# The per-layer gate projection in Strassen's scheme, three of its four weight units by seven products

### Which function is being tuned?

```python
for i in range(DEPTH):                       # DEPTH = 2, x is [1, 512, 1024]
    ...
    x = x + hierarchical_moe(rmsnorm(x, g_ffn[i]), ...)
    ple_gate = jax.nn.sigmoid(rmsnorm(x, g_ple[i]) @ w_ple_gate[i])   # w_ple_gate[i] is 1024 x 1024
    x = x + (p[i] @ w_ple[i]) * ple_gate
return rmsnorm(x, g_final)                   # then the second block begins
```

### What does the change do?

The first unit of each layer's gate stays plain, but its two tiles are now made together, k step by k step. The other three are laid out in quarters and multiplied in Strassen's scheme: VectorE makes four input sums, GpSimd three weight sums of each unit in separate storage and one in place, and each pair of tiles is combined from its products. The norm's sum moves from within the third tile to ahead of the sixth of the first such unit's seven products. In the last layer, the squares of the last four tiles come behind the last additions. GpSimd's weight sums for these units stand ahead of those for the next matrix. Plain units no longer take a turn of the two sets of weight-sum storage.

```diff
-    return u + cut(w_a, 512) + cut(w_b, 512) + output_units(w_o) + cut(w_ple, 1024) + cut(w_ple_gate, 256)
+    return u + cut(w_a, 512) + cut(w_b, 512) + output_units(w_o) + cut(w_ple, 1024) + [unit_of(w_ple_gate, 0, D, 0, 256)] \
+        + [quartered(w_ple_gate, 0, D, 256 * n) for n in range(1, 4)]
...
+def squares_after(n):
+
+    return ((0, 1), (2, 3), (), (4, 5, 6, 7))[n]
...
+        def gate_blocks():
+
+            t = [sum_tiles(BIGF[:, (4 + i) * D:(5 + i) * D], 4) for i in range(4)]
+            return {"B11": HP[:, 0:4, 0:NH], "B12": HP[:, 0:4, NH:S], "B21": HP[:, 4:8, 0:NH], "B22": HP[:, 4:8, NH:S],
+                    "T1": t[0], "T2": t[1], "T3": t[2], "T4": t[3]}
...
-            def late_sum():
-
-                pe.wait_ge(Q["sq_used"], now.next("sq_used", KD))
-                pe.matmul(PS[:, 6, :], ONES, ACC, start=True, stop=True)\
-                    .then_inc(Q["late_sum"], now.inc("late_sum"))
...
-            def new_item(units, token=False):
-
-                n = st["generic"] = st.get("generic", -1) + (not token)
+            def new_item(units, token=False, plain=False):
+
+                n = st["generic"] = st.get("generic", -1) + (not token and not plain)
                 u = len(at["items"])
                 at["items"].append({"units": units, "token": token, "set": n % 2,
                                     "before": None if token else last_of_set[n % 2]})
-                if not token:
+                if not token and not plain:
                     last_of_set[n % 2] = u
...
-            def new_group(first=None):
+            def new_group(first=None, behind=0):
 
                 g = len(at["groups"])
                 at["groups"].append({"set": 1 - at["groups"][-1]["set"] if first is None else first})
-                n = g if first is not None else g - 1
+                n = g - behind if first is not None else g - 1
...
-            def quartered_unit(t0, first=None, hook=lambda name: None, src=HT):
+            def quartered_unit(t0, first=None, hook=lambda name: None, src=HT, blocks=None):
 
                 w = unit()
                 u = new_item([st["unit"]])
                 g = new_group(first)
-                b = input_blocks(src)
+                b = blocks or input_blocks(src)
...
-                    u, g = new_item([st["unit"]]), new_group(None if i else 0)
+                    u, g = new_item([st["unit"]], plain=i == 0), new_group(None if i else 0, 1 - f)
...
+            def layer_gate(L):
+
+                t0 = next_sums(4)
+                w = unit().rearrange("p (k c) -> p k c", k=KD)
+                t = now.count("lin_ready")
+                for k in range(KD):
+                    pe.wait_ge(Q["raw_ready"], now.next("raw_ready", (2, 0)[k] if k < 2 else 1))
+                    tiles = [pe.matmul(PS[:, (t + m) % 2, :], w[:, k, m * P:(m + 1) * P], HP[:, k, :], start=k == 0,
+                                       stop=k == KD - 1) for m in range(2)]
+                for mm in tiles:
+                    mm.then_inc(Q["lin_ready"], now.inc("lin_ready"))
+                unit_used("lin_ready")
+                at[f"gate{L}"] = (len(at["items"]), len(at["groups"]))
+
+                def gate_sum(name):
+                    if name == "P7":
+                        norm_sum(KD)
+                quartered_unit(t0, 1, gate_sum, blocks=gate_blocks())
+                drained("lin_ready")
+                drained("gate_ready")
+                for n in range(2):
+                    quartered_unit(t0, blocks=gate_blocks())
+                pe.wait_ge(Q["tile_done"], 2 * (len(at["groups"]) - 1))
...
-                for m in range(KD):
-                    if m % 2 == 0:
-                        w = unit().rearrange("p (k c) -> p k c", k=KD)
-                    name = ("lin_ready", "gate_ready")[m % 2]
-                    ps = opened[name]()
-                    for k in range(KD):
-                        if m == 0:
-                            pe.wait_ge(Q["raw_ready"], now.next("raw_ready", (2, 0)[k] if k < 2 else 1))
-                        mm = pe.matmul(ps, w[:, k, m % 2 * P:(m % 2 + 1) * P], HP[:, k, :], start=k == 0,
-                                       stop=k == KD - 1)
-                        if m == 2 and k == 1:
-                            late_sum()
-                    mm.then_inc(Q[name], now.inc(name))
-                    if m % 2:
-                        unit_used("gate_ready")
+                layer_gate(L)
...
-                for k in range(KD):
+                v.wait_ge(Q["raw_ready"], now.next("raw_ready", KD))
+                for i in range(4):
+                    input_sums(gate_blocks(), slice(i, i + 1))
                     sum_square()
-                now.skip("raw_ready", KD)
+                    sum_square()
                 at[f"ple{L}"] = now.count("lin_free")
-                v.wait_ge(Q["rstd_ready"], now.next("rstd_ready"))
+                rstd_wait()
                 begin_sum("x_ready")
 
                 def ple_gate(k):
-                    ps, free = (lin_take(), "lin_free") if k % 2 == 0 else (gate_tile(), "gate_free")
-                    v.wait_ge(*now.prev())
-                    v.tensor_tensor(G[:, k, :], ps, RSTD[:, :], ALU.mult).then_inc(Q[free], now.inc(free))
+                    ps = lin_take()
+                    v.wait_ge(*now.prev())
+                    v.tensor_tensor(G[:, k, :], ps, RSTD[:, :], ALU.mult).then_inc(Q["lin_free"], now.inc("lin_free"))
+
+                def ple_scale(k):
+                    v.wait_ge(*now.prev())
+                    v.tensor_tensor(G[:, k, :], G[:, k, :], RSTD[:, :], ALU.mult)\
+                        .then_inc(Q["ple_scaled"], now.inc("ple_scaled"))
 
                 def ple_add(k):
                     v.wait_ge(Q["e_gate"], now.next("e_gate"))
                     v.wait_ge(*now.prev())
-                    v.tensor_tensor(TMP[:, 0, :], HT[:, k, :], G[:, k, :], ALU.mult)\
+                    v.tensor_tensor(G[:, k, :], HT[:, k, :], G[:, k, :], ALU.mult)\
                         .then_inc(Q["dve_step"], now.inc("dve_step"))
                     v.wait_ge(*now.prev())
-                    v.tensor_tensor(XT[:, k, :], XT[:, k, :], TMP[:, 0, :], ALU.add)\
+                    v.tensor_tensor(XT[:, k, :], XT[:, k, :], G[:, k, :], ALU.add)\
                         .then_inc(Q["x_ready"], now.inc("x_ready"))
 
-                ple_gate(0)
-                for k in range(KD):
-                    if k + 1 < KD:
-                        ple_gate(k + 1)
-                    ple_add(k)
-                    for n in range(4, KD) if k == KD - 1 else range(max(k - 2, 0), min(k - 1, 4)):
-                        if L == LAYERS - 1:
-                            sum_square_two(n)
-                        else:
-                            sum_square()
+                for n in range(KD // 2):
+                    if n == 0:
+                        ple_gate(0)
+                        ple_gate(1)
+                    else:
+                        quarter_sums(at[f"gate{L}"][1] + n - 1, GF[:, 2 * n * S:(2 * n + 2) * S])
+                        ple_scale(2 * n)
+                        ple_scale(2 * n + 1)
+                    ple_add(2 * n)
+                    ple_add(2 * n + 1)
+                    if L < LAYERS - 1:
+                        sum_square()
+                        sum_square()
+                    else:
+                        for k in squares_after(n):
+                            sum_square_two(k)
...
-                root(6, "late_sum", now.next("late_sum"))
+                inverse_root(D)
                 act.preload_act_table_set("sigmoid_and_others")
-                for k in range(KD):
-                    if k % 2 == 0:
-                        act.wait_ge(Q["lin_free"], at[f"ple{L}"] + k // 2 + 1)
-                    else:
-                        act.wait_ge(Q["gate_free"], now.count("gate_free") + 1)
-                    act.wait_ge(*now.prev())
-                    act.activation(G[:, k, :], G[:, k, :], ACT.Sigmoid).then_inc(Q["e_gate"], now.inc("e_gate"))
-                    if k % 2:
-                        now.skip("gate_ready")
-                        now.skip("gate_free")
-                    done = range(5, KD) if k == KD - 1 else range(max(k - 2, 0), k - 1)
-                    for n in done:
-                        tile_added(n)
+                for n in range(KD // 2):
+                    if n:
+                        first_product(at[f"gate{L}"][1] + n - 1)
+                    for k in (2 * n, 2 * n + 1):
+                        if n == 0:
+                            act.wait_ge(Q["lin_free"], at[f"ple{L}"] + k + 1)
+                        else:
+                            act.wait_ge(Q["ple_scaled"], (KD - 2) * L + k - 1)
+                        act.wait_ge(*now.prev())
+                        act.activation(G[:, k, :], G[:, k, :], ACT.Sigmoid).then_inc(Q["e_gate"], now.inc("e_gate"))
```

(22 more changed lines are left out.)

### Where does the old version spend its time?

The page is one execution under the profiler, slowest core; times in us unless marked ns, Lnnn a source line. Parts: engine busy times, 40 slices in busy tenths (PEclk is TensorE's granted clock), DMA queues, the critical chain, the costliest instruction groups (busy, mean ns, idle before and its releaser), DMA issues.

```text
span 2973.5 us, 31527 instructions
## 1 busy us (share of the span) xinstructions
PE 2909.3 (98%) x12298; PEld 1855.3 (62%) x12298; DVE 1363.2 (46%) x2249; ACT 600.5 (20%) x1034; POOL 912.3 (31%) x732
## 2 busy tenths in 40 slices
PE   9999999999999999999999999999999999999998
PEld 7865464333468754643333588888764445888887
DVE  6733543333436435432444554442674464644442
ACT  2035322000210263220001400001313351300000
POOL 5500022554124110215551154443310102344442
PEclk9999999999999999999999999999999999999999
DMA  5211125999622201249998222222321211222220
GB/s 192 86 71 43 43 92 197 389 389 394 244 71 87 84 29 57 71 155 372 378 375 332 81 89 85 85 86 86 112 77 57 71 43 57 86 85 85 85 99 29
DMA packets 84229, 412.78 MB, mean 139 GB/s; under 512 B 27620, under 2 KB 30096, under 8 KB 37616
## 3 DMA queue, kind: packets, MB, share of 16 engines
q1 hardware_dynamic: 57664, 387.57, 34.3%
q0 software_dynamic: 26416, 23.19, 2.4%
HBM read 513.38 MB, written 31.46 MB: 183 GB/s over the span
## 4 chain that ended last, share of the span: by engine, by line
PE 91%; DMA 4%; DVE 3%; issue 1%; ACT 1%; SPq 0%; POOL 0%; DVEq 0%; ACTq 0%
PE PS L1138 38%; PE PS L1070 9%; PE PS L634 8%; PE PS L1092 5%; PE PS L619 5%; PE PS L712 4%; PE PS L1311 4%; DMA ring<-in_experts_gu 3%; PE PS L592 3%; PE PS L867 1%; PE PS L551 1%; PE PS L807 1%; PE PS L924 1%; PE PS L995 1%; PE PS L933 1%
## 5 line engine op out<-in xcount | busy, mean ns | idle before, releaser
L3181 POOL TENSOR_TENSOR ATT<-ring 128x512 f32<-128x512 f32 (+1 forms) x97 | 126.1, 1300 | 1154.1 <-PE PS L1138 618.7
L1138 PE MATMUL PS<-G,ATT 128*128 128x256 f32 x1344 | 317.8, 379 | 0.0
L1138 PE MATMUL PS<-HT,ring 128*128 128x256 f32 x1376 | 313.8, 379 | 0.0
L1138 PE MATMUL PS<-G,ring 128*128 128x256 f32 x1216 | 287.6, 379 | 0.0
L1138 PEld LDWEIGHTS PS<-HT,ring 128*128 128x128 f32 x1376 | 261.2, 190 | 38.7 <-issue 3.2
L1138 PEld LDWEIGHTS PS<-G,ATT 128*128 128x128 f32 x1344 | 255.4, 190 | 36.0 <-issue 1.2
L634 PE MATMUL PS<-HT,ring 128*128 128x512 f32 x576 | 263.3, 600 | 0.0
L1138 PEld LDWEIGHTS PS<-G,ring 128*128 128x128 f32 x1216 | 231.1, 190 | 31.8 <-issue 0.5
L2892 ACT ACTIVATE TMP<-PS 128x256 f32<-128x256 f32 x91 | 34.9, 383 | 1048.8 <-PE PS L1138 931.7
L1070 PE MATMUL PS<-ring,G 128*64 128x512 f32 x1024 | 229.0, 596 | 9.4 <-DMA ring<-in_experts_gu 8.9
L634 PEld LDWEIGHTS PS<-HT,ring 128*128 128x128 f32 x576 | 104.5, 190 | 127.4 <-issue 120.9
(11 more groups left out here) (393 smaller groups left out, 4384.9 us busy)
## 6 DMA issues: line engine op xcount, KB each, us to landing
ring<-in_stream SPq DMA_DIRECT2D x163, 1024.0 KB, 4.8
ring<-in_experts_gu SPq DMA_DIRECT2D x128, 1024.0 KB, 9.6
ring<-in_experts_down SPq DMA_DIRECT2D x64, 1024.0 KB, 9.9
G<-expert_rows SPq DMA_DIRECT2D x8, 1024.0 KB, 7.5
h_tokens<-G POOLq DMA_DIRECT2D x4, 1024.0 KB, 4.4
G<-h_tokens,ATT POOLq DMA_INDIRECT x156, 7.0
XT<-in_xT SPq DMA_DIRECT2D x1, 1024.0 KB, 8.1
G<-in_pT POOLq DMA_DIRECT2D x2, 512.0 KB, 6.2
```

The lines of the kernel that those rows point to most:

```text
L1138: mm = pe.matmul(product(g, name), x[:, k * P:(k + 1) * P], y[:, k, :], start=first and k == 0 and name in opening, stop=last and k == h - ...
L3181: pool.tensor_tensor(a["S1"], a["A21"], a["A22"], ALU.add)\
```

### What were the times without the change?

| | us |
|---|---|
| median of 3 runs (lowest to highest) | 2976.97 (2975.96 to 2978.3) |
| profiled execution, its own time | 2975.24 |
| profiled execution, span | 2973.5 |
| TensorE busy | 2909.3 (98%) |
| TensorE weight loads | 1855.3 (62%) |
| VectorE busy | 1363.2 (46%) |
| ScalarE busy | 600.5 (20%) |
| GpSimd busy | 912.3 (31%) |

### What was predicted before the run?

TensorE, busy 98% of the span, was taken to bound the kernel. From 2977 us, 9.8 us saved in six gate units and 2 us added for contention gave 2969 us, between 2966 and 2974.

### What happened to the run time?

The kernel needs nearly the same time, 0.33% more.

The changed kernel takes 2987.5 us (median of 7 runs, 2985.8 to 2988.35), the kernel before beside it 2978.07 us (7 runs): ratio 1.0033, 95% interval 1.0023 to 1.0042. It is 9.4 us slower, where 8 us faster was forecast.

A forecast was written before the change was run, and what follows sets the result against it.

The forecast's parts named there:

- A unit by seven products: Gate units on TensorE: 12.09 us each instead of 13.73 us, three in each of two layers, 9.8 us less.
- A pair of tiles: Combining a gate unit's products with scaling, sigmoids, additions and squares: about 11 us of chain against 12.09 us of TensorE work.
- Four input sums and eight squares: Start of the gate stage: done about 11 us after the last scaled input, ahead of the moved norm sum.
- moved norm sum: The norm's ones-matmul in the gate stage: moved, not added, coming some 22 us into the stage.
- Contention: GpSimd's weight sums slow VectorE additions beside them, 1.64 us for 0.69; 2 us off the gain, mostly in the last layer.
- The last two tiles: Behind the gate's last unit: ready some 9 us later, tile 7 asked for only after 12 us; no wait.
- The named way to the other side: Contention pushes combining beyond 12 us; TensorE waits 2 us or more in six units, about 2980 us; slower by over 0.2%: 0.06.

### Why was the prediction wrong?

The time went the other way: 2969 us forecast, 2987.5 us measured, against 2978.07 us before. The main cause is that GpSimd's weight sums, of the gate's last unit and of the next matrix, now stand beside VectorE's combining of the gate. (Before, they stood beside the first two tiles only, and ahead of each later tile VectorE had some 3.9 us to spare.) In the first layer they stretch that chain from 10.6 us to 13.1 and 14.3 us for each pair of tiles, more than the 12.09 us that TensorE needs for a unit; in the last layer a pair took 15.0 us, where it took 12.2 us without them. The lag adds up and falls due at the end of the stage. With these sums cut to one column or moved away, so that none stood beside the chain, the kernel took 2970.06 us, 6.5 us less than before. (That kernel shows the cause and is no replacement: it leaves out sums that the result needs.)

- *A unit by seven products saves 13.73 - 12.09 us, six units 9.8 us.* Right: the changed units took 12.09 us, and with nothing to wait for, the first layer's stage fell from 69.6 to 64.7 us.
- *A pair of tiles needs about 11 us of VectorE and ScalarE, against 12.09 us; it just fits.* Right only for the engines by themselves, and only in the first layer: 10.6 us measured without GpSimd beside them. In the last layer a pair with two squares for each tile took 12.2 us even so, and TensorE waited 0.77 us for the seventh tile. With 1.5 us to spare in a unit, one or two stretched additions use it up.
- *Four input sums and eight squares take about 11 us and are done ahead of the moved norm sum.* Right in its result: 11.1 us without GpSimd's sums, 15.6 us with them, as contention was left out here too; they were done at 804.0 us, 2.1 us ahead of the norm sum.
- *Contention costs 2 us in all, mostly in the last layer.* This is the step that failed. The price of one collision was read rightly, 1.64 us for 0.69 us, but the number of collisions was not counted. A unit's four weight sums take over 6 us beside VectorE, and in the first layer 3, 4 and 3 of the SBUF-only additions and multiplications of the first three pairs fell beside them at 0.9 us more each. That makes 9 us, and the last combining began that much later than it did without the sums (38.1 us behind the chain's start, for 29.2 us). TensorE's waits add up to 8.1 us in the first layer and 7.7 us in the last.
- *The last two tiles are ready 9 us behind the last unit, TensorE asks for the last only after 12 us.* Wrong through the same step. The sum took the chain as waiting for TensorE when the last unit ends. It was behind: combining of the last pair began at 846.65 us, 12 us after the unit had ended, and the seventh tile came at 853.4 us. With the chain free of contention it began 3.1 us after, and TensorE did not wait in the first layer.
- *The named way to the other side, combining beyond 12 us in each unit and about 2980 us.* This is what happened, and a kernel slower by over 0.2% had been given a chance of 0.06. The place was another: the forecast had TensorE waiting 2 us or more in each of six units, but only 1.33 us of the 15.8 us fell between units of the gate. Of the rest 4.6 us was for banks at the start of the next matrix and 9.9 us for its seventh input tile.
- *Not in the sum: the granted clock.* Behind the waits eight passes took 5.57 and 6.29 us, where they took 3.70 us behind a wait of 0.75 us in the kernel without gate sums: 4.5 us more. The granted clock was 0.66 and 0.56 of 2.4 GHz there, so part of these passes ran at 1.2 GHz. Saving 9.8, waits 15.8 and clock 4.5 give +10.5 us; the stages grew by 5.6 + 6.1 = 11.7 us. That is the profiled executions, 12.4 us apart in all; the medians are 9.4 us apart.
- *The moved norm sum.* It did not hold TensorE in the changed kernel, but the chain starts behind it. With it one product earlier and the contention left, the kernel took 2985.93 us, 1.6 us less. The stages shrank by 1.4 and 4.1 us, and 1.4 us of the latter returned as a wait behind the stage. So the start of the chain matters too, and less than the sums beside it, without which the kernel took 17.4 us less.
- *Moving sums instead of dropping them*, which the prediction did not weigh: with the next matrix's sums delayed beyond the last addition the kernel took 2982.81 us, and with early sums of the gate's last unit in own storage besides, 2979.5 us. The stages then took 66.1 and 67.2 us, both below the 69.6 us of before, but behind the last one the delayed sums met the held-back squares, and the norm sum waited 5.97 us. No kernel here that computes everything was faster than before.

The Trainium skill, page "SBUF — State Buffer", section "Who interferes with whom", says that a VectorE instruction with two SBUF inputs competes with a GpSimd instruction that reads SBUF, and one with at most one SBUF input outside certain modes does not. The trace agrees: 1.57 to 1.64 us for 0.69 us with both operands in SBUF, 0.42 us unchanged with one in PS.

Still open: between the two gates the changed kernel's span grew by another 1 us (from the end of the first stage to the start of the second, 770.1 us for 769.0 us; in the other kernels it took 769.0 to 771.0 us), and the kernel without sums beside either chain stayed 0.9 us above what its stages and its one wait behind them explain. Neither was followed up. The cost of the slower clock by itself was read from the rows; no run kept TensorE busy during the waits. No run gave the last layer's sums a place that meets neither the chain nor the squares.

### What carries over to other kernels?

Before work is moved from a full engine to idle ones, add up the chain of one round on them, count every VectorE addition with both operands in SBUF that will run beside GpSimd's, and compare the sum with the round of the full engine: 10.6 us against 12.09 us looked safe, 13 to 15 us was not. Do so for each layer by itself, as one with more steps in a round may not fit even alone (12.2 us here). A chain that is slower than its producer shows no wait while buffers last; look for the sum of its lag where the next stage wants the last result. A burst that is moved away must be followed to its new place, as it will meet something else there.

### What did the runs show of the hardware?

- GpSimd's and VectorE's additions with both operands in SBUF take turns: GpSimd's 1.26 us become 1.6 to 1.7 us, VectorE's 0.69 us 1.6 us, and its 128x1024 sum 2.1 to 2.2 us for 1.23 us (GpSimd's addition then up to 2.25 us).
- A float32 copy of 128x512 on VectorE, which reads only one operand, was stretched as well: 1.30 us beside GpSimd (790.67 us in the changed kernel), 0.43 us alone.
- A wait of TensorE of 6.3 us cost more than itself: the granted clock was 0.76 in it and 0.66 in the passes behind it, 1.9 us over eight passes. After the 5.95 us wait in the kernel without gate sums it was 0.50, that is 1.2 GHz, over the next 4 us. With the next matrix's sums delayed, eight passes took 3.70 us behind a wait of 1.80 us in the last layer, and 5.32 us behind one of 2.19 us in the first.
